# Mixture of experts: gathering the rows of two experts with one choice matrix of 256 columns

**Profile.** How to read it: one execution, slowest core, us unless ns; L and a number is a source line. 1 busy time by engine, 2 the same in 40 slices (tenths; PEclk the granted TensorE clock), 3 DMA queues, 4 the chain that set the end, 5 groups by cost and what they waited for, 6 DMA issues and landing times.

```text
span 2480.2 us, 30703 instructions
## 1 busy us (share of the span) xinstructions
PE 2331.4 (94%) x12633; PEld 1916.2 (77%) x12633; DVE 1838.7 (74%) x2231; ACT 1330.6 (54%) x1335; POOL 34.2 (1%) x62
## 2 busy tenths in 40 slices
PE   7979999988899999999999999997989999888998
PEld 4666999657578888888888888875768997656998
DVE  4746564675778888888988888875747887765886
ACT  3332543442467777677777777763444433464432
POOL 1000000000000000000000000000000000000000
PEclk9988999997899999999999999997989999879999
DMA  9625655571589999999999999992415554402552
GB/s 345 234 111 186 196 187 187 198 268 43 156 298 352 365 350 365 352 360 355 362 354 361 353 362 355 361 347 100 157 32 180 186 184 131 135 1 84 185 185 101
DMA packets 281266, 584.43 MB, mean 236 GB/s; under 512 B 12014, under 2 KB 86876, under 8 KB 280992
## 3 DMA queue, kind: packets, MB, share of 16 engines
q1 hardware_dynamic: 277584, 572.33, 65.4%
q0 software_dynamic: 3536, 10.08, 1.4%
HBM read 581.32 MB, written 1.05 MB: 235 GB/s over the span
## 4 chain that ended last, share of the span: by engine, by line
PE 85%; DVE 8%; ACT 4%; DMA 2%; issue 1%; DVEq 0%; POOL 0%; ACTq 0%; POOLq 0%
PE ps L1256 24%; PE ps L1258 24%; PE ps L1257 24%; PE ps L1298 2%; DVE w_lo L1853 2%; PE ps L1362 1%; DMA raw<-in_w_ada 1%; PE ps L1377 1%; PE ps L1619 1%; PE ps L1400 1%; ACT arena L973 1%; PE ps L1477 1%; DVE arena L2061 1%; DVE arena L1870 1%; PE ps L1636 1%
## 5 line engine op out<-in xcount | busy, mean ns | idle before, releaser
L877 ACT ACTIVATE w_hi<-raw 128x2048 fp32r<-128x2048 f32 x500 | 948.7, 1906 | 435.0 <-PE ps L1258 317.0
L1853 DVE TENSOR_TENSOR w_lo<-raw,w_hi 128x2048 fp32r<-128x2048 f32 x500 | 1117.3, 2272 | 25.6 <-ACT w_hi L877 23.6
L1256 PE MATMUL ps<-w_hi,xT_hi 128*128 128x512 f32 (+1 forms) x1408 | 553.9, 393 | 14.0 <-DVE w_lo L1853 5.8
L1257 PE MATMUL ps<-w_lo,xT_hi 128*128 128x512 f32 (+1 forms) x1408 | 546.4, 388 | 0.0
L1258 PE MATMUL ps<-w_hi,xT_lo 128*128 128x512 f32 (+1 forms) x1408 | 546.3, 388 | 0.0
L1256 PEld LDWEIGHTS ps<-w_hi,xT_hi 128*128 128x128 f32 x1408 | 270.4, 192 | 69.3 <-issue 8.1
L1258 PEld LDWEIGHTS ps<-w_hi,xT_lo 128*128 128x128 f32 x1408 | 270.1, 192 | 54.0
L1257 PEld LDWEIGHTS ps<-w_lo,xT_hi 128*128 128x128 f32 x1408 | 270.8, 192 | 50.7
L1256 PE MATMUL ps<-xT_hi,w_hi 128*128 128x256 f32 x1056 | 299.7, 284 | 4.7 <-DVE xT_lo L1903 4.7
L1257 PE MATMUL ps<-xT_lo,w_hi 128*128 128x256 f32 x1056 | 299.4, 284 | 0.0
L1258 PE MATMUL ps<-xT_hi,w_lo 128*128 128x256 f32 x1056 | 299.4, 283 | 0.0
(11 more groups left out here) (345 smaller groups left out, 2050.2 us busy)
## 6 DMA issues: line engine op xcount, KB each, us to landing
raw<-in_moe_w_gate SPq DMA_DIRECT2D x112, 1024.0 KB, 5.9
raw<-in_moe_w_up SPq DMA_DIRECT2D x112, 1024.0 KB, 5.4
raw<-in_moe_w_down SPq DMA_DIRECT2D x112, 1024.0 KB, 5.7
raw<-in_w_ada SPq DMA_DIRECT2D x48, 1024.0 KB, 7.8
raw<-in_f_w_up SPq DMA_DIRECT2D x44, 1024.0 KB, 5.0
raw<-in_f_w_down SPq DMA_DIRECT2D x22, 1024.0 KB, 5.1
raw<-in_w_in SPq DMA_DIRECT2D x20, 1024.0 KB, 7.9
raw<-in_a_w_in SPq DMA_DIRECT2D x12, 1024.0 KB, 5.2
```

Source lines behind the costliest of these rows:

```text
L877: act.activation(w_hi[:, k % HI, 0:size], raw[:, r, 0:size], ACT.Copy).then_inc(ring.w_hi_ready, 1)
L1256: pe.matmul(out_, lh, rh, start=start, stop=False)
L1257: pe.matmul(out_, lh, rl, start=False, stop=False)
L1853: dve.tensor_tensor(w_lo[:, k % RAW, 0:size], raw[:, k % RAW, 0:size], w_hi[:, k % HI, 0:size].bitcast(F32), ALU.subtract).then_inc(ring.w ...
```

**Timings so far.**

| what | value |
|---|---|
| time, median of 3 runs | 2475.71 us (2468.77 to 2479.25) |
| the profiled execution: its time, its span | 2482.26 us, 2480.2 us |
| TensorE matmul busy | 2331.4 us (94%) |
| VectorE busy | 1838.7 us (74%) |
| ScalarE busy | 1330.6 us (54%) |
| chain that ended last, by engine | PE 85%, DVE 8%, ACT 4%, DMA 2% |
| expert weight loads | 336 of 1024.0 KB, median 5.4 to 5.9 us from issue to landing |
| expert stage, by the trace | first gather at 683.2 us, last scatter at 1682.6 us |

**Task.**

```python
def moe_swiglu(h, w_router, w_gate, w_up, w_down):
    logits = jnp.einsum('bsd,de->bse', h, w_router).astype(jnp.float32)
    top_v, top_i = lax.top_k(logits, TOP_K)
    wts = jax.nn.softmax(top_v, axis=-1)
    gates = jnp.sum(jax.nn.one_hot(top_i, N_EXPERTS, dtype=jnp.float32) * wts[..., None], axis=-2)

    def per_seq(args):
        hb, gb = args
        a = jnp.einsum('sd,edf->sef', hb, w_gate)
        u = jnp.einsum('sd,edf->sef', hb, w_up)
        act = jax.nn.silu(a) * u * gb[:, :, None]
        return jnp.einsum('sef,efd->sd', act, w_down)

    return lax.map(per_seq, (h, gates.astype(h.dtype)))
```

**Change tried.** One choice matrix has 256 columns and picks the rows of two experts. A first gather of both halves stands ahead of expert 0 (experts 0 and 1, into the whole of `xT_hi` and `xT_lo`); the next pair is gathered behind groups 4 and 5 of each odd expert, half of the 1024 values at a time, 16 matmuls of 256 columns in each half. Since the current expert's rows are still in use then, gathered rows have three places in turn instead of two. ScalarE and VectorE split a half with four operations each, on 256 elements, where they had two of 512 for one expert (for the first pair two of 512 in each half). Half 1 waits until VectorE has taken half 0 out of the same two banks; the first gather uses two other banks for it.

```diff
--- before.py
+++ after.py
@@ -592,8 +592,24 @@
         back = em(256, b=2)
         er = Cut(arena_r, em.at)
         e_hi, e_lo = er(D), er(D)
-        pick = er(256, b=2)
+        pick = er(512, b=2)
         backT = er(256)
+        third_hi, third_lo = er(D, c=KC), er(D, c=KC)
+
+        def gathered_places(e):
+
+            if e % 3 == 2:
+                return third_hi, third_lo
+            return [x[:, :, e % 3 * P:e % 3 * P + P] for x in (xT_hi, xT_lo)]
+
+        def pair_places(e, c):
+
+            if e == 0:
+                return [(slice(0, T), xT_hi[:, c:c + 2, :], xT_lo[:, c:c + 2, :])]
+            return [(slice(j * P, j * P + P), *(x[:, c:c + 2, :] for x in gathered_places(e + j))) for j in range(2)]
+
+        def pair_sums(bank, k):
+            return ps[:, bank + k, :].rearrange("p (c t) -> p c t", c=2)
         cond_rows = Cut(arena, 8192)(128, rows=KC)
         lb_rows = Cut(arena, a1 + 6912)(768, b=2)
 
@@ -905,20 +921,20 @@
                     act.activation(aT_hi[:, :, 0:P], ps[:, 2, :].rearrange("p (j t) -> p j t", j=NT),
                                    ACT.Copy).then_inc(to.act_hi, 1)
 
-                def gathered_high(e):
-                    x0 = e % 2 * P
+                def gathered_high(e, half, bank=6):
                     act.wait_ge(to.gathered, got(to.gathered))
                     for k in range(2):
-                        act.activation(xT_hi[:, 4 * k:4 * k + 4, x0:x0 + P],
-                                       ps[:, 6 + k, :].rearrange("p (c t) -> p c t", c=4),
-                                       ACT.Copy).then_inc(to.xg_hi_ready, 1)
+                        for t, hi, lo in pair_places(e, 4 * half + 2 * k):
+                            last = act.activation(hi, pair_sums(bank, k)[:, :, t], ACT.Copy)
+                        last.then_inc(to.xg_hi_ready, 1)
 
                 def back_columns():
                     act.wait_ge(to.back_tr, got(to.back_tr))
                     act.activation(backT, ps[:, 3, 0:T], ACT.Copy).then_inc(to.back_sb, 1)
 
                 upto(base + 1, ring)
-                gathered_high(0)
+                gathered_high(0, 0)
+                gathered_high(0, 1, 2)
                 for i, (e, g) in enumerate(GROUPS):
                     k = base + first_slot(i)
                     upto(k + 1 + HI - 1, ring)
@@ -931,8 +947,9 @@
                     if g == 4:
                         upto(k + 5 + HI - 1, ring)
                         back_columns()
-                        if e + 1 < N_EXPERTS:
-                            gathered_high(e + 1)
+                    if e % 2 and e + 1 < N_EXPERTS and g in (4, 5):
+                        upto(k + 5 + HI - 1, ring)
+                        gathered_high(e + 1, g - 4)
                 upto(base + first_slot(len(GROUPS) - 1) + 5 + HI - 1, ring)
                 act_high()
 
@@ -1463,12 +1480,12 @@
                     return [w[:, k % of, :].rearrange("p (k f) -> p k f", k=nk) for w, of in ((w_hi, HI), (w_lo, RAW))]
 
                 def rows_slot(e, bank, part):
-                    x0 = e % 2 * P
+                    xh, xl = gathered_places(e)
                     hi, lo = expert_slot(4)
                     for k in range(4):
                         c = 4 * part + k
-                        last = three(ps[:, bank, :], xT_hi[:, c, x0:x0 + P], xT_lo[:, c, x0:x0 + P], hi[:, k, :],
-                                     lo[:, k, :], c == 0, c == KC - 1)
+                        last = three(ps[:, bank, :], xh[:, c, :], xl[:, c, :], hi[:, k, :], lo[:, k, :],
+                                     c == 0, c == KC - 1)
                     last.then_inc(ring.w_used, 1)
 
                 def hidden_columns():
@@ -1490,13 +1507,16 @@
                                              g == E_GROUPS - 1 and j == NT - 1)
                         last.then_inc(ring.w_used, 1)
 
-                def gather(e):
-                    if e >= 2:
+                def gather(e, half, bank=6):
+                    if e:
 
                         pe.wait_ge(to.taken, 2 * (e - 1))
-                    for c in range(KC):
+                    if e and half:
+
+                        pe.wait_ge(to.xg_ready, e + 1)
+                    for c in range(4 * half, 4 * half + 4):
                         for b in range(TB):
-                            out_ = ps[:, 6 + c // 4, c % 4 * P:(c % 4 + 1) * P]
+                            out_ = pair_sums(bank, c % 4 // 2)[:, c % 2, :]
                             pe.matmul(out_, H_hi[:, b, c * P:(c + 1) * P], pick[:, b, :], start=b == 0, stop=False)
                             last = pe.matmul(out_, H_lo[:, b, c * P:(c + 1) * P], pick[:, b, :], start=False, stop=b == 1)
                     last.then_inc(to.gathered, 1)
@@ -1521,10 +1541,11 @@
 
                 pe.wait_ge(rows_low, 1)
                 pe.wait_ge(to.picked, got(to.picked))
-                gather(0)
+                gather(0, 0)
+                gather(0, 1, 2)
                 for i, (e, g) in enumerate(GROUPS):
-                    if g == 0:
-                        pe.wait_ge(to.xg_ready, got(to.xg_ready, 2))
+                    if g == 0 and e % 2 == 0:
+                        pe.wait_ge(to.xg_ready, e + 2)
                     if i:
 
                         pe.wait_ge(to.silu_done, got(to.silu_done))
@@ -1543,8 +1564,8 @@
                     if g == 4:
                         pe.wait_ge(to.picked, got(to.picked))
                         back_columns()
-                        if e + 1 < N_EXPERTS:
-                            gather(e + 1)
+                    if e % 2 and e + 1 < N_EXPERTS and g in (4, 5):
+                        gather(e + 1, g - 4)
                 hidden_columns()
                 down(E_GROUPS - 1)
                 for b in range(TB):
@@ -2187,19 +2208,22 @@
                     beat().then_inc(to.picked, 1)
                     dve.wait_ge(to.picked, sent(to.picked))
 
-                def gathered_low(e):
-                    x0 = e % 2 * P
+                def gathered_low(e, half, bank=6):
                     for k in range(2):
                         dve.wait_ge(to.xg_hi_ready, got(to.xg_hi_ready))
-                        dve.tensor_tensor(xT_lo[:, 4 * k:4 * k + 4, x0:x0 + P],
-                                          ps[:, 6 + k, :].rearrange("p (c t) -> p c t", c=4),
-                                          xT_hi[:, 4 * k:4 * k + 4, x0:x0 + P].bitcast(F32),
-                                          ALU.subtract).then_inc(to.xg_ready, 1)
-
-                chosen_rows(pick, 0, chosen)
+                        for t, hi, lo in pair_places(e, 4 * half + 2 * k):
+                            last = dve.tensor_tensor(lo, pair_sums(bank, k)[:, :, t], hi.bitcast(F32), ALU.subtract)
+                    last.then_inc(to.xg_ready, 1)
+
+                def pair_chosen(e):
+                    for j in range(2):
+                        chosen_rows(pick[:, :, j * P:j * P + P], e + j, chosen)
+
+                pair_chosen(0)
                 signal_picked()
                 upto(base + 1, ring)
-                gathered_low(0)
+                gathered_low(0, 0)
+                gathered_low(0, 1, 2)
                 if between:
                     between()
                 for i, (e, g) in enumerate(GROUPS):
@@ -2220,12 +2244,12 @@
                         take(to, e - 1, 1)
                     if g == 3:
                         chosen_rows(back, e, chosen)
-                        if e + 1 < N_EXPERTS:
-                            chosen_rows(pick, e + 1, chosen)
+                        if e % 2 and e + 1 < N_EXPERTS:
+                            pair_chosen(e + 1)
                         signal_picked()
-                    if g == 4 and e + 1 < N_EXPERTS:
+                    if e % 2 and e + 1 < N_EXPERTS and g in (4, 5):
                         upto(k + 5 + 2, ring)
-                        gathered_low(e + 1)
+                        gathered_low(e + 1, g - 4)
                 upto(base + first_slot(len(GROUPS) - 1) + 5 + 2, ring)
                 act_low()
```

**Outcome.** New time over old: 0.9975, so close to no change.

The changed kernel takes 2472.39 us (median of 20 runs, 2461.06 to 2477.06); the kernel before, run beside it, takes 2476.53 us (20 runs, 2468.77 to 2483.8). The ratio is 0.9975, with a 95% interval of 0.9965 to 0.9986: faster by about 6 us (the medians alone lie 4.1 us apart), where 12.5 us was forecast. The time lies inside the predicted range of 2456 to 2474 us, near its upper end. The profiled execution took 2475.32 us with a span of 2473.5 us, 6.7 us under the span of before.

The account below looks back on a forecast made before the run. The prediction took TensorE to bound the expert stage: 13.2 us gained in the gathers, against 0.73 us for two more choices, net 12.5 us, with a microsecond or so allowed for weight waits. It forecast 2464 us, range 2456 to 2474 us.

Parts of the forecast that it names:

- TensorE bounds the stage: In the expert stage TensorE is the limit, so work taken from it shortens the run unless the weight stream stops it.
- a gather of 256 columns costs as much as one of 128: In the gathers, matmuls of 128 columns start 0.11 us apart, of 256 columns 0.12 us: doubling costs almost nothing.
- The forecast of 13.2 us: Gain on TensorE's path: eight gathers of 32 matmuls take 28.6 us, four pairs of 32 take 15.4 us.
- Two more choice operations ahead of the first gather: Before the first gather, which nothing hides, two choice operations more cost 0.73 us.
- The weight stream may eat a microsecond or so: In even experts, 119.7 us of weights against about 121 us of TensorE barely fits; waits may cost a microsecond or so.
- Splits and choices stay hidden: Behind odd experts, more and smaller splits of gathered rows stay hidden, VectorE being about two slots ahead of TensorE.
- The strongest way to the other side: Six half-gathers stall TensorE through late weights: 27 us back, about 2490 us; slower by over 0.5% had chance 0.09.

**Why the prediction was half right.**

The kernel became faster by 0.25% (ratio 0.9975), not by the 0.5% of the forecast. That 2472.39 us still lies in the predicted range is owed to the width of the range: the losses below had no term in its sum. **The gather itself gave back what was forecast, and about half of that was lost again. The main cause, 4.3 us, is the address of the new third place for gathered rows: matmuls that read it as their stationary side follow each other after 0.234 us instead of 0.227 us. Smaller losses are six choice operations in one piece on VectorE (1.3 us) and a stretch at half clock in the first group (1.6 us), whose cause is open.**

- *TensorE bounds the stage, and a gather of 256 columns costs as much as one of 128.* Right. Matmuls of 256 columns started 0.12 us apart, and the groups of the stage show 13.5 us saved. The forecast of 13.2 us held the first gather too; for the gathers in the groups alone, seven before and three after, its own numbers give 13.6 us.
- *Two more choice operations ahead of the first gather, 0.73 us, nothing hides them.* Right: four choices took 1.50 us instead of 0.73 us, and from the first choice to the first gather it was 1.83 us instead of 1.06 us. From there to the first gate matmul it was 6.02 us instead of 6.04 us, so nothing made up for it and nothing came on top.
- *The weight stream may eat a microsecond or so, since even experts have no gather any more.* It ate nothing that shows. The stream ran at 368 GB/s as before, ScalarE's waits for weights fell from 105 to 67 us, and plain groups of experts without a gather took 16.81 us as before. The sum behind this step was off: seven groups and the scatter of an even expert take TensorE 119.8 us, not about 121 us, so against the 119.7 us that an expert's 44.04 MB take at 368 GB/s next to no margin was left. It did no harm, and 368 GB/s is not shown to be the stream's limit: 44.04 MB in 119.8 us is just the rate at which TensorE used the weights up.
- *The third place* had no term in the forecast. The changed kernel keeps gathered rows in three places in turn instead of two, and they were taken to be equally good wherever they lie. This is the step that failed, and the main cause of the lost half. In the two of eight experts that use the third place (experts 2 and 5) a matmul that reads it follows its predecessor after 0.234 us instead of 0.227 us, and a group (a seventh of an expert) takes 17.12 us instead of 16.81 us: 14 groups, 4.3 us. The place's 512-byte chunks start at 480 past a multiple of 512 bytes, those of the older places at 128 past. Moved by 32 bytes (to 0 past) the group took 17.05 us; moved by 64 bytes (32 past) 17.13 us; moved by 160 bytes (128 past, like the older places) 16.81 us. With chunks twice as far apart at 0 past it stayed at 17.05 us. So the whole cost goes with the start. How it comes about is not shown: the records of the weight loads themselves are 188 ns long on either place.
- *Splits and choices stay hidden, as VectorE is about two slots ahead.* Wrong for the choices. Writing the choice matrix for two experts puts six operations (2.2 us) between two splits of weights in three groups, and TensorE then waited about half a microsecond in each: 1.3 us in all against the same groups before, one of which had 0.24 us of waiting already. With the choices divided over two experts these groups took 16.82 us in expert 1, and in the other two no more than their plain neighbours. The splits of the gathered rows did stay hidden: the groups in which they stand are longer only by their half gather.
- The first group ran at half clock for part of its time and took 18.1 us instead of 16.5 us. This is so in all seven traces of kernels that gather pairs, and not in the one trace of the kernel before. A filling product ahead of the gather changed nothing (18.06 us). Nor is a wait just ahead of the fall enough: TensorE waited 2.01 us for the gathered rows there, but 2.08 us in the kernel before, with the clock staying up. What lowers the clock is open, and with one trace of before, also whether the change does.
- The strongest way to the other side, 27 us of waits at the half gathers, did not happen: VectorE's waits for the gathered high parts fell from 30.7 us to 17.4 us in all.

The gains and losses in the groups add up to 7.2 us of gain, where the stage as measured is 7.1 us shorter; with the 0.77 us ahead of the first gather, 6.3 us remain. Trace and times agree within the interval (3.5 to 8.7 us).

On the start of an operand, the Trainium skill's page "SBUF — State Buffer", section "Operand start alignment", says that an fp32 operand must start at a multiple of 4 bytes, and calls this a matter of legality, not speed. This case agrees: every start tried was such a multiple, and the spacing went from 0.2265 us (128 past a multiple of 512) over 0.2326 us (0 past) to 0.234 us (480 past). The page "TensorE: Matmul & The Clock Gate", section "Back-to-back issue gap", says that in a stream of weight loads and matmuls the spacing of matmuls is set by the weight load and the matmul together. The trace agrees as far as it goes: the address of the stationary operand alone changed the spacing from 0.227 us to 0.234 us, with the moving operand left as it was.

What stays open: whether the start counts by itself or against the start of the moving operand (the weight tiles also lie at 128 past a multiple of 512 here), whether its period is 512 or 256 bytes, and why the low parts at 192 past, which only every third matmul read, had the longest distance of all behind them (0.2356 us).

**What to carry to other kernels.**

When a change puts a matmul operand into a new buffer, price the buffer too: look for the same matmul on an old and on a new place in the trace, and compare the distances of their starts, since busy time and waits hide a few nanoseconds that recur hundreds of times. If they differ, try the buffer where the fast ones start, here at 128 past a multiple of 512 bytes. And when work is bundled to save calls on the busiest engine, look at what the bundle puts in one piece on the engine that feeds it.

**What the runs showed of the hardware.**

- Matmuls of 512 columns whose stationary operands start at 128, 0, 32 and 480 past a multiple of 512 bytes followed each other after 0.2265 to 0.228, 0.2326, 0.2335 and 0.234 us. Where every third one started at 192 past and the others at 128 past, the next followed it after 0.2356 us and the others after 0.2284 us.
- Matmuls of 128 and of 256 columns in this data type started 0.11 and 0.12 us apart: the wider one is almost free.
- Short waits of TensorE hide in the records of its matmuls, which are longer (0.39 us) than the distance of two (0.23 us): a hole of 0.47 us was reported as a wait of 0.32 us, and the 100 us around it as 99.69% busy.
- At half clock matmuls of 512 columns started 0.43 us apart, at full clock 0.23 us.
